# Rotating queries and keys on VectorE alone, the sine products written to the partner's partitions

## What was changed

The permutation matrices and TensorE's part of the rotation are gone. VectorE multiplies each group of partitions (32 in the ab stage, 64 in the c stage) by the sines and writes the result to the partitions of its partner half; the sign that the permutation matrix had is in the table of sines (plus for the lower half of a head, minus for the upper). The products of one tile are not waited for one by one, only together; then the cosine product follows and the addition, as before. VectorE waits for its own norm (`head_normed`) ahead of the sine products. The order on VectorE of heads, rotations and gates is the same; on TensorE the two waits of the gate transposes for `rot_sin` are gone. The function `rope`, which nothing calls, is removed; the constants have two matrices of 64 KB less.

```diff
-(IDENT, ONES, TINY, BLK64, U_LE, U_GE, ROT32, ROT64, SWAP, M_PREV, M_NEXT, DFT_C, DFT_S, SEL) = range(14)
+(IDENT, ONES, TINY, BLK64, U_LE, U_GE, SWAP, M_PREV, M_NEXT, DFT_C, DFT_S, SEL) = range(12)
...
-        t[n], t[n + 1] = np.cos(ang), np.sin(ang)
+        t[n], t[n + 1] = np.cos(ang), np.where(i[:, None] % head < head // 2, 1, -1) * np.sin(ang)
...
-            def rotations(pe, n):
-                for u, src in rot_lots[n]:
-                    i = rot_no[u]
-                    head_wait(pe, "head_normed", u + 1)
-                    if i >= 2:
-                        pe.wait_ge(R_["rot_sin"].sem, R_["rot_sin"].at(i - 1))
-                    pe.matmul(ps[:, (4, 7)[i % 2], :], mats[:, rot_mat, :], src, start=True, stop=True)\
-                      .then_inc(R_["rot"].sem, 1)
+                half, cos, sin, rot_tmp = turn
+                rot_lots = [[(u, src) for u, (src, m, _) in js if m == LAT] for js in jobs_of]
 
             def rotated(dve, n):
                 if tables is not None and n == 0:
                     dve.wait_ge(mats_in, tables_at[0])
                 for u, t in rot_lots[n]:
-                    i = rot_no[u]
-                    dve.wait_ge(R_["rot"].sem, R_["rot"].at(i + 1))
+                    head_wait(dve, "head_normed", u + 1)
+                    for p0 in range(0, P, half):
+                        p1 = p0 + half if p0 // half % 2 == 0 else p0 - half
+                        v_order.mark(dve.tensor_tensor(rot_tmp[p0:p0 + half, :], t[p1:p1 + half, :],
+                                                       sin[p1:p1 + half, :], ALU.mult))
+                    dve.wait_ge(v_order.sem, v_order.n)
                     v_order.step(dve, dve.tensor_tensor(t, t, cos, ALU.mult))
-                    dve.tensor_tensor(rot_tmp, ps[:, (4, 7)[i % 2], :], sin, ALU.mult).then_inc(R_["rot_sin"].sem, 1)
-                    dve.wait_ge(R_["rot_sin"].sem, R_["rot_sin"].at(i + 1))
                     v_order.step(dve, dve.tensor_tensor(t, t, rot_tmp, ALU.add))
...
-                        for lot in (y for y in rot_after.values() if rot_at.get(y, (y + 2, 0)) == (n, m)):
-                            rotations(pe, lot)
-                        if u == rot_late:
-                            rotations(pe, rot_after[None])
...
                 if (n, m) == (4, 0):
                     self.wait(pe, "gate_logs", 1)
-                    pe.wait_ge(S["rot_sin"].sem, S["rot_sin"].at(4))
...
                 elif (n, m) == (6, 0):
                     self.wait(pe, "gate_rows", 1)
-                    pe.wait_ge(S["rot_sin"].sem, S["rot_sin"].at(5))
...
-                    turn=(ROT32, rope_tabs[:, 0, :], rope_tabs[:, 1, :], ada_rows[:, 0:LAT]), narrow_to=kb[0:32, 0, :], paced=(1,), rot_at={1: (3, 2), 2: (4, 3)},
+                    turn=(32, rope_tabs[:, 0, :], rope_tabs[:, 1, :], ada_rows[:, 0:LAT]), narrow_to=kb[0:32, 0, :], paced=(1,),
...
-                    head_jobs=head_jobs, head_mat=ones, turn=(ROT64, tabs[:, 0, :], tabs[:, 1, :], ada_rows[:, 0:LAT]),
+                    head_jobs=head_jobs, head_mat=ones, turn=(64, tabs[:, 0, :], tabs[:, 1, :], ada_rows[:, 0:LAT]),
```

More of the change, by code:

```diff
@@ L68, in shape_constants @@
     m[U_GE] = i[:, None] >= i[None, :]
[L69 to L72, removed]
     m[SWAP] = np.roll(np.eye(P), 64, axis=0)
@@ L1018, in units_stage @@
         def units_stage(slab0, units, norm, narrow, bias_rows, cleared=(), ada=None,
-                        on_dve=None, on_act=None, head_jobs=(), head_mat=None, head=P, post=None, w_low=None, lead=None, gates=None, turn=None, narrow_to=None, tables=None, parts_ahead=False, paced=(), rot_at={}):
+                        on_dve=None, on_act=None, head_jobs=(), head_mat=None, head=P, post=None, w_low=None, lead=None, gates=None, turn=None, narrow_to=None, tables=None, parts_ahead=False, paced=()):
             jobs_of = [[] for _ in units]
@@ L1067, in head_roots @@
                                    scale=1.0 / head).then_inc(H["head_std"].sem, 1)
-            R_ = named("rot", "rot_sin")
-            rot_no, rot_lots = {}, []
+            rot_lots = []
             if turn is not None:
[L1072 to L1079, removed]
-            def rotations(pe, n):
-                for u, src in rot_lots[n]:
-                    i = rot_no[u]
-                    head_wait(pe, "head_normed", u + 1)
-                    if i >= 2:
-                        pe.wait_ge(R_["rot_sin"].sem, R_["rot_sin"].at(i - 1))
-                    pe.matmul(ps[:, (4, 7)[i % 2], :], mats[:, rot_mat, :], src, start=True, stop=True)\
-                      .then_inc(R_["rot"].sem, 1)
+                half, cos, sin, rot_tmp = turn
+                rot_lots = [[(u, src) for u, (src, m, _) in js if m == LAT] for js in jobs_of]
             def rotated(dve, n):
@@ L1400, in units_stage @@
                 x.close(n_jobs)
-            for x in R_.values():
-                x.close(len(rot_no))
             if ada:
@@ L2959, in head_norms @@
                 R[n].close(len(jobs))
[L2961 to L2983, removed]
         def attention(jobs, scale, bufs, made):
```

## What the kernel has to compute

```python
def apply_rope(x, cos, sin):
    half = x.shape[-1] // 2
    xf = x.astype(jnp.float32)
    x1, x2 = xf[..., :half], xf[..., half:]
    cs, sn = cos[:, None, :], sin[:, None, :]
    return jnp.concatenate([x1 * cs - x2 * sn, x2 * cs + x1 * sn], axis=-1).astype(x.dtype)

# layer 0: heads of 64                      layer 1: heads of 128
cos, sin = axial_rope_tables(t, B_HEAD_DIM)  # C_HEAD_DIM in layer 1
qb_l, kb_l = apply_rope(qb_l, cos, sin), apply_rope(kb_l, cos, sin)
```

## The kernel as it stood

| | |
|---|---|
| median of three runs | 2414.76 us |
| span of the profiled execution | 2414.3 us |
| instructions | 34943 |
| TensorE busy | 2308.8 us |
| VectorE busy | 1123.1 us |
| ScalarE busy | 802.9 us |
| GpSimd busy | 969.4 us |
| permutation products (L1087) | 30 records, one half of a float32 product each |
| VectorE's three steps of a rotation (L1096, L1097, L1099) | 15 instructions each |

### One profiled run, no edit

The page is one execution under the profiler, slowest core; times in us unless marked ns, Lnnn a source line. Parts: engine busy times, 40 slices in busy tenths (PEclk is TensorE's granted clock), DMA queues, the critical chain, the costliest instruction groups (busy, mean ns, idle before and its releaser), DMA issues. The chain is left out here.

```text
span 2414.3 us, 34943 instructions
## 1 busy us (share of the span) xinstructions
PE 2308.8 (96%) x14335; PEld 1908.2 (79%) x14335; DVE 1123.1 (47%) x1876; ACT 802.9 (33%) x1406; POOL 969.4 (40%) x639
## 2 busy tenths in 40 slices
PE   6999989999998999989999999999999999999999
PEld 5876757778776789956788888888887787788887
DVE  3647468656645750668254151423338751511111
ACT  4434353332325312456131121111233463322222
POOL 1236325555552222325235352434423124645653
PEclk8999989999999999989999999999999999999999
DMA  8335235535543112014111132322112002323321
GB/s 271 107 99 181 88 105 190 164 121 162 163 153 106 36 53 70 19 53 158 53 53 62 62 123 69 104 87 70 53 48 76 26 1 70 97 96 105 100 79 48
DMA packets 227571, 228.23 MB, mean 95 GB/s; under 512 B 7439, under 2 KB 225507, under 8 KB 227427
## 3 DMA queue, kind: packets, MB, share of 16 engines
q1 hardware_dynamic: 227091, 226.09, 29.3%
q10 hardware_dynamic: 336, 0.11, 0.0%
HBM read 224.08 MB, written 2.10 MB: 94 GB/s over the span
## 5 line engine op out<-in xcount | busy, mean ns | idle before, releaser
L1533 POOL TENSOR_TENSOR w_lo<-ring,w_hi 128x1024 fp32r<-128x1024 f32 x124 | 302.5, 2444 | 365.4 <-ACT w_hi L1527 365.4
L2478 DVE SCALAR_TENSOR_TENSOR xT<-ps,mods,xT 128x512 f32<-128x512 f32 (+1 forms) x160 | 108.4, 683 | 547.9 <-PE ps L1595 513.2
L1527 ACT ACTIVATE w_hi<-ring 128x1024 fp32r<-128x1024 f32 x124 | 130.6, 1057 | 491.1 <-PE ps L1595 491.1
L1593 PE MATMUL ps<-hidden_hi,w_hi 128*128 128x512 f32 (+1 forms) x768 | 272.5, 355 | 0.0
L1594 PE MATMUL ps<-hidden_lo,w_hi 128*128 128x512 f32 (+1 forms) x768 | 272.0, 354 | 0.0
L1595 PE MATMUL ps<-hidden_hi,w_lo 128*128 128x512 f32 (+1 forms) x768 | 271.7, 354 | 0.0
L2769 DVE SCALAR_TENSOR_TENSOR ffn_sums<-ps,cols,ffn_sums 128x441 f32<-128x441 f32 (+2 forms) x352 | 214.9, 688 | 108.8 <-ACT ffn_sums L2688 108.8
L1593 PE MATMUL ps<-h_hi,w_hi 128*128 128x512 f32 (+1 forms) x720 | 255.2, 354 | 0.0
L1594 PE MATMUL ps<-h_lo,w_hi 128*128 128x512 f32 (+1 forms) x720 | 255.0, 354 | 0.0
L1595 PE MATMUL ps<-h_hi,w_lo 128*128 128x512 f32 (+1 forms) x720 | 254.7, 354 | 0.0
L2711 POOL TENSOR_TENSOR ffn_w_lo<-ring,ffn_w_hi 128x1024 fp32r<-128x1024 f32 (+2 forms) x76 | 162.1, 2134 | 215.5 <-ACT ffn_w_hi L2661 215.5
(11 more groups left out here) (470 smaller groups left out, 5062.8 us busy)
## 6 DMA issues: line engine op xcount, KB each, us to landing
ring<-in_mlp_w SPq DMA_DIRECT2D x64, 1024.0 KB, 5.3
ring<-in_ada_w SPq DMA_DIRECT2D x48, 1024.0 KB, 5.4
ring<-in_w_ada SPq DMA_DIRECT2D x24, 1024.0 KB, 5.2
ring<-in_ffn_w_up SPq DMA_DIRECT2D x22, 1024.0 KB, 5.2
ring<-in_ab_w_in SPq DMA_DIRECT2D x11, 1024.0 KB, 5.3
ring<-in_ffn_w_down SPq DMA_DIRECT2D x12, 768.0 KB, 4.6
ring<-in_w_in SPq DMA_DIRECT2D x8, 1024.0 KB, 8.8
ring<-in_c_w_in SPq DMA_DIRECT2D x6, 1024.0 KB, 5.0
```

The costliest lines, as they stand in the source:

```text
L1527: act.activation(w_hi[m][:, 0:x["kt"], :], ring[:, x["n"] % NS, 0:x["kt"], m * P:(m + 1) * P], ACT.Copy).then_inc(SW["w_hi"].sem, 1)
L1533: pool.tensor_tensor(w_lo[m][:, 0:x["kt"], :], ring[:, x["n"] % NS, 0:x["kt"], m * P:(m + 1) * P], w_hi[m][:, 0:x["kt"], :].bitcast(F32), ...
L1593: pe.matmul(o, w_hi[m][:, k, :], h, start=(k == 0), stop=False)
L2478: return nc.vector.scalar_tensor_tensor(x, bank, column_of(gates, t * 2 + 2 * gate + r), x, ALU.mult, ALU.add)
```

## On the chip

New time over old: 1.0081, so slower.

| | before | after |
|---|---|---|
| median of the runs (4 each, on one chip) | 2414.76 us | 2436.36 us (2431.34 to 2436.44) |
| ratio, 95% interval | | 1.0081 [1.0068, 1.0093] |
| span of the profiled execution | 2414.3 us | 2434.5 us |
| granted TensorE clock, mean | 0.980 | 0.971 |

The kernel is slower by 0.8%, near the 2435 us of the forecast. How much of that nearness is by the forecast's own steps is the question of all that follows: its terms were 4.4 us too high together, and something it had not counted made up for them.

A forecast was written before the change was run, and what follows sets the result against it. VectorE was taken to bound both edited stretches, TensorE mostly not. Ab stage +11.4, c stage +7.2 and clock at attention +1.5 sum to 20.1; with the 2414.3 us span and 0.5 around it, 2435 us, range 2421 to 2443.

The forecast's parts named there:

- Price of a narrow product: VectorE's rotations: a sine product on fewer partitions costs as much as a full one, 0.69 us, starting 0.725 apart.
- costlier crossing: Rival, VectorE's rotations: writing to other partitions slows each of 40 narrow products by 0.2 us; 2447 us, chance 0.07.
- faster: Rival, VectorE's rotations: a narrow product's price goes by partitions, so rotations cost what they did; 2408 us, chance 0.04.
- cheap meetings: Rival, both stages: narrow products 0.60 apart, one GpSimd subtraction meets them per stage, clock costs nothing; 2421 us, chance 0.17.
- Meetings: VectorE's rotations: products of two SBUF tiles stand still 2.1 us per GpSimd subtraction; c stage +0.5, bounds -1 to +3.
- Earlier start of VectorE's rotations: Ab stage: TensorE's head sums come 1.7 us sooner, so VectorE's rotations start at 831.05 instead of 832.75.
- The stall behind (4,1): Ab stage: TensorE stands 12.7 us for VectorE's gate copies and goes on 9.3 us later than before.
- The scans: Ab stage: VectorE's gate scans start at 879.3 where they started at 867.84, giving +11.4 us.
- the clock term: Ab stage: lower granted TensorE clock after its 12.7 us stand for the gate copies, put at 2 us.
- Attention: Behind the c stage: TensorE stands over 15 us, its clock falls, and the first scores lose 1.5 us.
- The scans and all behind them move by this: Ab stage: the scans' +11.4 us passes on in full, since nothing behind is idle enough to give it back.
- The c stage: C stage: ten tiles at 0.725 more (+7.25), a 0.53 wait gone, subtractions +0.5; +7.2 us together.

The follow-up runs named there:

- zero_sub: Kernel after, but GpSimd writes zeros in place of its weight subtractions in the ab and c stages; 2418.11 us, 1.0003 of the kernel before.
- keep_pe: Kernel after, with unused TensorE products of the same size where the permutation products were; 2439.96 us, 1.0089 of the kernel before.
- c_only: Kernel before with the new rotation in the c stage alone, the ab stage keeping the old one; 2424.98 us, 1.0032.
- warm: Kernel after, with filler products on TensorE where it stands, 50 at (4,1) and 80 ending the c stage; 2437.2 us, 1.0074 of the kernel before.
- late_c_old: Kernel after, with ab rotations moved behind VectorE's last gate result and the old rotation in the c stage; 2410.70 us (0.9965), again 2410.18 (0.9977).
- ab_only: Kernel before with the new rotation in the ab stage alone, the c stage keeping the old one; 2428.37 us, 1.0049.
- before_zero: Kernel before, but GpSimd writes zeros in place of its weight subtractions in the ab and c stages; 2408.86 us, 0.9971.
- late: Kernel after, with the five ab-stage rotations moved behind VectorE's last gate result; 2418.74 us, 1.0005 of the kernel before.

## Review

### Why the prediction was right, and where it was not

**Confirmed steps.** *Price of a narrow product*: 0.69 us on 32 and on 64 partitions alike, 0.71 apart, forecast 0.69 and 0.725. So costlier crossing and faster are out, and so is the 0.60 of cheap meetings, whose total of 2421 needed one meeting in each stage. *Meetings*: three subtractions in the first four tiles and one in the key tile, 2.0 to 2.2 us each, as forecast; that they are the cause is shown by zero_sub. *Earlier start of VectorE's rotations*: 39.4 us behind the first cut, 41.1 before; 1.7, as forecast. *The stall behind (4,1)*: 12.58 us (12.7). TensorE goes on at 863.63, less the 1.43 by which the ab stage began later, where it did at 853.00: 9.2 later (9.3). *The scans* start at 880.10 - 1.43 = 878.67, where they did at 867.84: 10.8 (11.4); the difference is the clock term, 1.5 us where 2 was put. *Attention*: idle for 18.10 (over 15), and 1.4 (1.5).

**The step that failed: "The scans and all behind them move by this".** The gate rows are done 10.8 us later, as the scans are; TensorE's results behind them only 9.0, and the stage ends 7.9 later. The forecast looked for idle time behind the scans that could give something back and found none. It had read the low clock from 890 to 895 in the kernel before, but only as the price of a stall, to be added behind the new one; it did not ask whether that stretch itself would stay. In the kernel before TensorE stood 2.92 us and the low clock came right behind that, over 10 us in which it was busy without a gap. The windows of the kernel before:

```profile
889.00:893.00 4.00, 3.99 (x37) 3.99 (x38) 0.00 (x0) 0.00 (x0) 0.00 (x0) 0.51 0.00 0
893.00:899.00 6.00, 6.00 (x28) 5.91 (x29) 0.42 (x4) 0.47 (x2) 0.00 (x0) 0.50 0.01 3
```

TensorE's timeline there, kernel before; its gate transposes (L3457) took 3.96 us:

```profile
889.01 3.96 PE L3457 MATMUL ps<-mats,big 4*128 4x4 f32 x36 [2.92 <-DVE small L3563]
892.83 0.64 PE L3458 MATMUL ps<-small,mats 4*128 4x48 f32 x2
```

In after the same rows read 2.40 and 0.40, with 0.53 of idle time in front: the clock was at 0.50 from 894.4 to 901.2, where TensorE slowed only work that ended ahead of a wait it had to make anyway. The low stretch had in the main moved from the path into the wait's cover. From the end of that wait to the end of the stage TensorE has the same code in these kernels (us; "low clock" is how long the granted clock was 0.50 in that stretch):

| kernel | wait ends, behind the first cut | low clock behind it | from there to the stage's end |
|---|---|---|---|
| before | 97.4 | 10.2 | 89.35 |
| keep_pe | 108.2 | 10.2 | 89.34 |
| c_only | 97.3 | 6.8 | 87.87 |
| warm | 106.7 | 6.8 | 87.88 |
| late_c_old | 89.5 | 6.8 | 87.90 |
| after | 108.2 | 3.4 | 86.44 |
| ab_only | 108.1 | 3.4 | 86.44 |
| zero_sub | 95.1 | 3.4 | 86.43 |

The length goes by the low clock alone, whatever came before the wait: 2.9 us between before and after. With the scans' 10.8 for 11.4 that is the whole of the 3.5 by which the ab stage missed. keep_pe has its wait of 2.95 and its low stretch on the path (903.2 to 913.4, clock 0.50), as before, and its ab stretch is +10.9, near the 11.4 of the sum. warm has more of it over the transposes again than after and gains nothing from its 1.4. And c_only is the case in which the stretch alone moved: its ab stage is the code of before, part of its low clock lies ahead of the wait, the wait is 1.41 where it was 2.92, and the stage is 1.6 shorter. TensorE's row and two windows of it:

```profile
887.86 3.44 PE L3471 MATMUL ps<-mats,big 4*128 4x4 f32 x36 [1.41 <-DVE small L3577]
...
882.00:885.00 3.00, 3.00 (x15) 3.00 (x16) 3.00 (x1) 0.00 (x0) 2.05 (x1) 0.50 0.74 259
889.00:895.00 6.00, 6.00 (x39) 5.91 (x39) 0.42 (x4) 0.39 (x1) 0.00 (x0) 0.50 0.01 3
```

So unchanged code can shift by 1.5 us, half of the 2.9. Why the stretch fell where it fell in each kernel, and how much of the 2.9 is the edit's own doing, stays open.

**The c stage**: +6.4 for the +7.2 of the sum. The count and the price of the instructions hold (7.25), so does the wait that goes (0.53). The term that was mis-sized is the meetings, put at +0.5: VectorE stood still for 8.36 us in the stage before and for 7.61 after, -0.75, within the stated bounds. 7.25 - 0.53 - 0.75 is 6.0; some 0.4 is left, to which the distance of a norm from its first sine product belongs (0.79 where the cosine product had 0.67). zero_sub and before_zero say why that term is no constant: with the meetings gone from both, the edit costs 2.9 there.

**What the sum did not have.** The stretches without changed code are 1.4, 2.4 and 0.8 longer, 4.6 together, and 1.8 us lie around the span. There 0.5 was put, the median less the span of another, slower execution; within one run time and span lie 1.8 apart, in after (2436.31 and 2434.5) as in runs of the kernel before (2415.64 and 2413.8). The terms were 3.5 + 0.8 + 0.1 too high. So 20.1 + 0.5 was forecast and 20.2 + 1.8 in the profiled execution found, but not by the same parts: an error of 4.4 one way and one of 4.6 the other cancelled. That the total came out right to 1.5 us was luck. The 4.6 is not shown to be of the edit. The middle is the same code in all kernels, and in the twelve other profiled executions it went from -1.0 to +6.0 us against before, up for ab_only, warm and zero_sub, down for c_only; other runs of the kernel before lie between 2413.5 and 2420.9. It goes with how long the clock was low: in the middle 30.7 us in before and in the three kernels that gave 0.0 or -1.0 (c_only, keep_pe, before_zero), 41.0 in after and in the others that gave 2.1 to 2.4, 44.4 in warm. There is a pattern in it that may belong to the edit: where TensorE's products of the ab stage are gone, the middle is 2.1 us or more longer in all but late (-0.1); where they or products in their place are kept, it is -1.0 to 1.2. How a change 100 us and more earlier would do that remains open.

### What to carry to other kernels

Before work is moved from one engine to another, ask whether it stands in front of anything: these rotations were needed by no one for 100 us, and put behind the gates the new kind gains (late_c_old, 0.23 to 0.35% below before; the old kind there, no gain that the time can tell), while at its old place the new kind cost 8 us. An operation of this size cut by partitions costs its full price once for each piece (0.71 us here); cut by columns, little more than its price once (0.90 for 0.69). And a stall's price is not its length: look where the low clock lies in both kernels, since low clock that leaves the path or enters it was worth 1.4 to 2.9 us here, in one case without any change of the code.

### What I had not expected of the hardware

*Filled idle time brought no lasting clock.* With TensorE kept busy at (4,1), the clock was 1.00 there and 0.50 some 35 us later, over work. It was low for 10 us in that stage where it had been for 24 in after, and the stage took the same time to 0.1 us: the low clock saved had mostly lain where TensorE stood or was going to wait.

*A copy of five elements a partition can stand still too.* In the kernel after, beside two subtractions that began at 892.76 and took 4.68 together, VectorE:

```profile
892.96 2.19 DVE L3503 COPY small<-big 4x5 f32<-4x5 f32 x1
895.18 3.88 DVE L3505 TENSOR_TENSOR big<-big,small 4x1536 f32<-4x1536 f32 x1
```

The same form took 0.15 at 887.12, with GpSimd idle. The Trainium skill (SBUF — State Buffer, section on who interferes with whom) counts copies that run in a mode with both ports among what contends; that this copy ran in such a mode no run here shows. The forecast had looked only at instructions with two SBUF inputs. The kernel before has the same pair, so it moved nothing here.
